# Layer norms by halves of the tokens around the stage boundaries of a transformer kernel

**Profile.** How to read it: one execution, slowest core, us unless ns; L and a number is a source line. 1 busy time by engine, 2 the same in 40 slices (tenths; PEclk the granted TensorE clock), 3 DMA queues, 4 the chain that set the end, 5 groups by cost and what they waited for, 6 DMA issues and landing times.

```text
span 2974.8 us, 49206 instructions
## 1 busy us (share of the span) xinstructions
PE 2894.4 (97%) x20320; PEld 2398.0 (81%) x20320; DVE 1173.3 (39%) x1488; ACT 1134.2 (38%) x1324; POOL 826.9 (28%) x312
## 2 busy tenths in 40 slices
PE   8999999999999999999999999999999999999997
PEld 6787887787888888788788887888888788788886
DVE  3645653532332243443622324322253343632225
ACT  3557555322333335432333323333245432333324
POOL 4122222311011644261001153101535252011053
PEclk9999999999999999999999999999999999999999
DMA  4121111222222332101122242222332100122233
GB/s 180 43 78 58 58 43 72 85 99 87 99 90 108 131 119 86 58 2 36 66 98 99 99 142 88 100 98 99 141 108 100 58 16 30 57 99 99 98 128 114
DMA packets 36537, 257.74 MB, mean 87 GB/s; under 512 B 4080, under 2 KB 4128, under 8 KB 6432
## 3 DMA queue, kind: packets, MB, share of 16 engines
q1 hardware_dynamic: 34848, 249.71, 23.6%
q0 software_dynamic: 1536, 5.83, 0.6%
HBM read 253.36 MB, written 2.16 MB: 86 GB/s over the span
## 4 chain that ended last, share of the span: by engine, by line
PE 91%; DVE 4%; ACT 2%; issue 2%; POOL 2%; DMA 0%; ACTq 0%; DVEq 0%; POOLq 0%
PE ps L2239 49%; PE ps L1739 6%; PE ps L1694 5%; PE ps L1731 4%; PE ps L2373 3%; PE ps L2425 3%; PE ps L1038 2%; PE ps L2284 2%; PE ps L1024 1%; PE ps L1825 1%; POOL wl L1344 1%; PE ps L1810 1%; PE ps L1796 1%; PE ps L1749 1%; PE ps L573 1%
## 5 line engine op out<-in xcount | busy, mean ns | idle before, releaser
L1344 POOL TENSOR_TENSOR wl<-raw,wh 128x2048 fp32r<-128x2048 f32 x114 | 523.5, 4592 | 727.0 <-ACT wh L1950 726.7
L2239 PE MATMUL ps<-xh,wh 128*128 128x512 f32 x1584 | 623.3, 394 | 7.7 <-DVE wl L2060 4.8
L2239 PE MATMUL ps<-xl,wh 128*128 128x512 f32 x1584 | 618.1, 390 | 0.0
L2239 PE MATMUL ps<-xh,wl 128*128 128x512 f32 x1584 | 617.7, 390 | 0.0
L1950 ACT ACTIVATE wh<-raw 128x2048 fp32r<-128x2048 f32 x224 | 427.5, 1908 | 378.3 <-PE ps L2239 309.7
L2060 DVE TENSOR_TENSOR wl<-raw,wh 128x2048 fp32r<-128x2048 f32 x112 | 285.9, 2553 | 554.7 <-ACT wh L1950 552.0
L1915 POOL TENSOR_TENSOR hl<-hf,hh 128x1024 f32 x44 | 105.8, 2405 | 969.5 <-ACT hh L1960 969.5
L2239 PEld LDWEIGHTS ps<-xh,wh 128*128 128x128 f32 x1584 | 297.7, 188 | 74.7 <-DVE wl L2060 6.5
L2239 PEld LDWEIGHTS ps<-xh,wl 128*128 128x128 f32 x1584 | 298.1, 188 | 63.1
L2239 PEld LDWEIGHTS ps<-xl,wh 128*128 128x128 f32 x1584 | 298.0, 188 | 60.2
L2239 PE MATMUL ps<-hh,wh 128*128 128x512 f32 x704 | 276.9, 393 | 1.6 <-POOL wl L1344 1.2
(11 more groups left out here) (368 smaller groups left out, 4647.8 us busy)
## 6 DMA issues: line engine op xcount, KB each, us to landing
raw<-stream SPq DMA_DIRECT2D x232, 1024.0 KB, 4.8
btw<-bias_rows POOLq DMA_DIRECT2D x2, 1536.0 KB, 8.2
x<-x_in SPq DMA_DIRECT2D x4, 512.0 KB, 5.5
out<-x SPq DMA_DIRECT2D x4, 512.0 KB, 2.6
sgp<-sg POOLq DMA_DIRECT2D x2, 640.0 KB, 4.1
cst<-consts SPq DMA_DIRECT2D x1, 1156.0 KB, 9.0
c<-bias_consts SPq DMA_DIRECT2D x1, 1024.0 KB, 14.4
bt<-bias_rows POOLq DMA_DIRECT2D x2, 512.0 KB, 9.0
```

The lines of the kernel that those rows point to most:

```text
L1344: nc.gpsimd.tensor_tensor(wl[:, p, :], raw[:, p, :], wh[:, p, :].bitcast(F32), ALU.subtract).then_inc(s["chunk_lo"], 1)
L2239: mm = te.matmul(dst, wslice(w, k), r(k), start=(start and m == 0), stop=(stop and m == len(steps) - 1))
```

**Timings so far.**

- time, median of 3 (us): 2976.97 (2975.65 to 2977.07)
- profiled execution, time / span (us): 2976.7 / 2974.8
- mean granted TensorE clock: 0.988
- busy: TensorE, VectorE, ScalarE, GpSimd: 97%, 39%, 38%, 28%
- instructions: 49206

**Task.**

```python
def layer_norm(x, g, b):
    xf = x.astype(jnp.float32)
    mu = jnp.mean(xf, -1, keepdims=True)
    var = jnp.mean(jnp.square(xf - mu), -1, keepdims=True)
    return ((xf - mu) * lax.rsqrt(var + EPS_2) * g + b).astype(x.dtype)

for l in range(2):
    x = layer_norm(ALPHA * x + swiglu_half(x, ffn1_w1[l], ffn1_w3[l], ffn1_w2[l]), ln1_g[l], ln1_b[l])
    h = x @ w_in[l]
    ...
    mix = jnp.concatenate([out_a, out_b, out_c], axis=-1) @ w_out[l]
    x = layer_norm(ALPHA * x + mix, ln2_g[l], ln2_b[l])
    x = layer_norm(ALPHA * x + swiglu_half(x, ffn2_w1[l], ffn2_w3[l], ffn2_w2[l]), ln3_g[l], ln3_b[l])
```

**Modification.** The norm is split into tokens 0 to 255 (early) and 256 to 511 (late). The last output tile of an FFN stage (the last two of the mixer) is made in two halves in PSUM banks of their own; sums, columns, spread, centring, scaling and both parts of x follow for the early half and then for the late one. `first_two` walks both chunks through the early tokens first, and then through the late ones, with the late half's columns and spread between. GpSimd in place of VectorE subtracts for the lo part of the second of these chunks, in two halves, and for the first of them behind the mixer. The fillers (`busy`) are gone, a few sums of the last tile are taken in another way, and TensorE's loop over the two layers is unrolled in the program. The core of the diff (the waits' counts and the signal names are left out):

```diff
...
-        shift_ps, mean_ps, col_ps, rstd_ps = (ps[:, b, :] for b in (4, 5, 6, 7))
+        shift_ps = ps[:, 6, :]
+        COL_BANK = NORM_BANK = (6, 7)
+        LATE_BANK = {6: 5, 7: 4}
...
+            def rest_halves(l, w, n):
+                for h in range(2):
+                    if h:
+                        pool.wait_ge(s["chunk_hi"], n + 1)
+                    else:
+                        pool.wait_ge(s["half_hi"], l * 3 + w + 1)
+                        pool.wait_ge(s["chunk_lo"], n)
+                    c = slice(1024 * h, 1024 * h + 1024)
+                    gp.tensor_tensor(wl[:, 1, c], raw[:, 1, c], wh[:, 1, c].bitcast(F32), ALU.subtract).then_inc(*((s["chunk_lo"], 1) if h else (s["half_lo"], 1)))
...
+                root(0)
+                high(0, 0)
+                high(1, 0)
+                late_square(l, w, 7, lates)
+                half(chunk, 0)
+                high(2, 0)
+                half(chunk, 1)
+                high(3, 0)
+                root(1)
+                for k in range(4, KT):
+                    high(k, 0)
                 for k in range(KT):
-                    act.wait_ge(s["ln_scaled"], n * 8 + k + 1)
-                    ac.activation(xh[:, k, :], zn[:, k, :], ACT.Identity, bias=params[:, c + k:c + k + 1]).then_inc(s["ln_hi"], 1)
+                    high(k, 1)
...
-                dve.wait_ge(evac[1], n_evac(l, 1, off) + KT)
-
-            def rest_half(n, h):
-                c = slice(1024 * h, 1024 * h + 1024)
-                if h:
-                    dve.wait_ge(s["chunk_hi"], n + 1)
-                ve.tensor_tensor(wl[:, 1, c], raw[:, 1, c], wh[:, 1, c].bitcast(F32), ALU.subtract).then_inc(*((s["chunk_lo"], 1) if h else (s["apart_dve"], 1)))
-
-            def norm(l, w, last):
+
+                def late():
+                    dve.wait_ge(s["chunk_used"], c_no(l, off) + 16)
+                    ve.scalar_tensor_tensor(out=x[:, 7, 256:512], in0=ps[:, 4, 256:512], scalar=0.5 / ALPHA, in1=x[:, 7, 256:512], op0=ALU.mult, op1=ALU.add).then_inc(s["late_x"], 1)
+                norm(l, w, late)
...
+                columns(0)
+                if w == 1:
+                    late()
+                dve.wait_ge(s["early_wide"], n + 1)
+                for k in (0, 1):
+                    centre(k, 0)
+                    scaled(k, 0)
+                if w != 1:
+                    late()
+                low(0, 0)
+                low(1, 0)
+                for k in (2, 3):
+                    centre(k, 0)
+                    scaled(k, 0)
+                    low(k, 0)
+                columns(1)
+                centre(4, 0)
+                scaled(4, 0)
+                for k in range(5, KT):
+                    centre(k, 0)
+                    scaled(k, 0)
+                    low(k - 1, 0)
+                low(KT - 1, 0)
                 dve.wait_ge(s["ln_rstd"], n + 1)
-                scaled(0)
+                centre(0, 1)
+                scaled(0, 1)
                 for k in range(1, KT):
-                    centre(k)
-                    scaled(k)
-                    low(k - 1)
-                low(KT - 1)
+                    centre(k, 1)
+                    scaled(k, 1)
+                    low(k - 1, 1)
+                low(KT - 1, 1)
...
+                def last_tile(p, h, ks=range(11)):
+                    c = tokens_of(h)
+                    for k in ks:
+                        for a, (w_, r) in enumerate(((wh, hh), (wh, hl), (wl, hh))):
+                            mm = te.matmul(ps[:, 4 if h else 2, c], w_[:, p, k * P:(k + 1) * P], r[:, 11 * p + k, c],
+                                           start=(p == 0 and k == 0 and a == 0), stop=(p == 1 and k == 10 and a == 2))
+                    return mm
+                pe.wait_ge(s["chunk_lo"], n + 1)
+                last_tile(0, 0)
+                last_tile(0, 1).then_inc(s["chunk_used"], 1)
+                sums(l, w)
+                pe.wait_ge(s["chunk_lo"], n + 2)
+                last_tile(1, 0).then_inc(s["early_down"], 1)
+                last_tile(1, 1, range(5))
+                early_columns(l, w, (7,))
+                last_tile(1, 1, range(5, 9))
+                early_wide(l, w)
+                last_tile(1, 1, range(9, 11)).then_inc(s["chunk_used"], 1)
...
-                    for t in range(4):
-                        mm = te.matmul(dst[:, t * P:(t + 1) * P], lncol[:, m, t:t + 1].to_broadcast([P, P]), C("ident"), start=True, stop=True)
-                    mm.then_inc(s[name], 1)
-                busy(12)
...
+            def early_columns(l, w, tiles):
+
+                pe.wait_ge(s["early_square"], late_no(l, w) + len(tiles))
+                for k in tiles:
+                    by_token(0, 0, x[:, k, :], False, False)
+                    mm = by_token(0, 1, sqt[:, k % 2, :], False, k == 7)
+                mm.then_inc(s["early_columns"], 1)
+
+            def late_columns(l, w):
+
+                pe.wait_ge(s["ln_square"], (l * 3 + w) * 8 + 8)
+                for k in (6, 7) if w == 1 else (7,):
+                    by_token(1, 0, x[:, k, :], False, False)
+                    mm = by_token(1, 1, sqt[:, k % 2, :], False, k == 7)
+                mm.then_inc(s["ln_columns"], 1)
+
+            def spread_columns(h):
+
+                for m, c in ((0, 0), (3, 256)):
+                    for t in range(2):
+                        mm = te.matmul(ps[:, NORM_BANK[h], c + t * P:c + (t + 1) * P], lncol[:, m, 2 * h + t:2 * h + t + 1].to_broadcast([P, P]), C("ident"), start=True, stop=True)
+                return mm
+
+            def early_wide(l, w):
+
+                pe.wait_ge(s["early_column"], (l * 3 + w) * 4 + 4)
+                spread_columns(0).then_inc(s["early_wide"], 1)
+
+            def late_wide(l, w):
+
+                pe.wait_ge(s["ln_column"], (l * 3 + w) * 4 + 4)
+                spread_columns(1).then_inc(s["ln_rstd"], 1)
+
+            def first_two(l, off, w, ahead):
 
                 n = c_no(l, off)
                 for p in range(2):
                     pe.wait_ge(evac[p], n_evac(l, p, off))
                 pe.wait_ge(s["chunk_lo"], n + 1)
-
-                def products(p, k):
+                parts = l * 24 + w * 8
+
+                def products(p, k, h):
+                    t = tokens_of(h)
                     for j in range(2):
                         c = 256 * k + P * j
-                        for a, (w, r) in enumerate(((wh, xh), (wh, xl), (wl, xh))):
-                            mm = te.matmul(ps[:, 2 * p + j, :], w[:, p, c:c + P], r[:, k, :], start=(k == 0 and a == 0), stop=(k == KT - 1 and a == 2))
-                    if k == KT - 1:
+                        for a, (w_, r) in enumerate(((wh, xh), (wh, xl), (wl, xh))):
+                            mm = te.matmul(ps[:, 2 * p + j, t], w_[:, p, c:c + P], r[:, k, t], start=(k == 0 and a == 0), stop=(k == KT - 1 and a == 2))
+                    if k == KT - 1 and h:
                         mm.then_inc(s["chunk_used"], 1)
+
+                def second(k):
+                    if ahead is None or k == 4:
+                        pe.wait_ge(s["chunk_lo"], n + 2)
+                    elif k == 0:
+                        pe.wait_ge(s["half_lo"], ahead[0] * 3 + ahead[1] + 1)
+                        pe.wait_ge(s["late_x"], late_no(*ahead) + (2 if ahead[1] == 1 else 1))
+                    products(1, k, 0)
+                if ahead and ahead[1] == 1:
+                    pe.wait_ge(s["late_x"], late_no(*ahead) + 1)
                 for k in range(KT):
-                    ready(k)
-                    products(0, k)
-                    if k == 0:
-                        pe.wait_ge(s["chunk_lo"], n + 2)
-                    if k < 4:
-                        products(1, k)
-                for k in range(4, KT):
-                    products(1, k)
-
+                    pe.wait_ge(s["early_parts"], parts + k + 1)
+                    products(0, k, 0)
+                    if k >= 2:
+                        second(k - 2)
+                    if ahead and k == 3:
+                        late_columns(*ahead)
+                    if ahead and k == 5:
+                        late_wide(*ahead)
+                second(6)
+                second(7)
+                for k in range(KT):
+                    pe.wait_ge(s["x_parts"], parts + k + 1)
+                    products(0, k, 1)
+                    products(1, k, 1)
...
+                    regions = [(OUT_BANK[t], slice(0, 512))] if t < 6 else [(LATE_BANK[t] if half else OUT_BANK[t], tokens_of(half)) for half in halves]
+                    if n == OUT_HALVES.index((0, 6)):
+                        pe.wait_ge(evac[0], n_evac(l, 0, OFF_OUT) + 1)
                     for kk in ks:
                         k = OUT_K[h][kk]
                         if n == OUT_HALVES.index((1, 0)):
                             pe.wait_ge(s["mixed_lo"], l * 8 + 4 + kk + 1)
                         c = 512 * i + P * kk
```

(155 more changed lines are left out.)

83 lines of the change are left out of this document (36 added, 47 removed).

**Effect.** New time over old: 1.0283, so slower.

The changed kernel takes 3060.13 us (median of 4, 3059.56 to 3061.26) against 2976.31 us before: ratio 1.0283, 95% interval 1.0271 to 1.0296, 84 us slower. The profiled execution takes 3059.57 us with a span of 3057.9 us, and the mean granted TensorE clock is 0.971 (0.988 before).

What follows compares the result with a forecast made beforehand. TensorE, busy for 97% of the span, was taken to bound the kernel. Five times (4.7 - 0.8) = 19.5, about 5 for the first pair of chunks, -1 for the last norm: +23.5 us, 3000 us, range 2984 to 3014.

Steps and rivals of the forecast that it cites:

- The late release: Behind the first two chunks: chunk 0 free only 0.7 us before chunk 1, not 5.4, so each wait grows by 4.7 us.
- The norm by halves: At each norm: the gap of 9.4 us without a product becomes 8.6 us altogether, 0.8 us won.
- 2 for the gap: VectorE path from spread to first xl: six steps of 0.42 us, 2.5, less 0.7 of products behind the spread: 2 us.
- 2.6 for columns and spreads: At each norm: columns and spreads of both halves still cost TensorE time, 2.6 us by estimate.
- 2 for split products: At each norm: 162 products split in two, 0.119 us per 256 wide against 0.224 for 512, add about 2 us.
- The first terms: At each norm: 2 us for the gap proper, 2.6 for columns and spreads, about 2 for products split in two.
- both terms: At each norm: columns and spreads of both halves plus products split in two, 4.6 us forecast.
- about 2 us of waits: At each norm: VectorE's 1.27 us per half tile and chunk 1's rest on GpSimd behind ScalarE's rounding add about 2 us.
- GpSimd holds VectorE: Subtractions for xl may be held too; an addition on two SBUF operands took 4.59 us beside a GpSimd one.
- The first pair of chunks: The first two chunks that have no norm ahead: a loss of about 5 us.
- the end: The last norm, which ends the kernel: a gain of 1 us.

**Why the prediction was right in direction and wrong in size.**

I forecast 3000 us (2984 to 3014) for a kernel that went from 2976.3 to 3060.1 us: 23.5 us lost, where 84 were.

**The main cause.** At each stage boundary TensorE now goes through the first two weight chunks by halves of the tokens. That walk takes 34.4 us where it took 22.2 (means of the five behind a norm), and 62.9 us more over all six. The gap that the halves were to close gave back only 25.0 us in all, counted from the start of the last tile. Behind each walk comes a wait for the next chunk's weights, 28.0 us more in total. The stretches behind these waits lose 15 us more, of which unread products, put into the waits to keep the clock up, took back 13, and the kernel's end 2.9.

**The late release: right.** The forecast was that chunk 0, finished only 0.7 us before chunk 1, would lengthen each wait behind the walk by 4.7 us. The two traces show 4.7 (28.0 in six). With chunk 0 taken ahead of chunk 1 in the late half, and nothing else changed, five of the six waits were back at 1.1 to 1.45 us and the kernel took 3028.7 us, 31 us less. It is the largest effect of a single edit. It is not won for nothing: the six walks became 3.1 us longer.

**The norm by halves: the step that failed.** The forecast balanced a gap of 9.4 us before against 8.6 us after: 2 for the gap, 2.6 for columns and spreads, 2 for split products and about 2 for waits. That was to gain 0.8 us per norm.

The first terms held. At the first norm TensorE stands 2.0 us before the walk. The walk's own products and columns take 24.7 us at full clock, 3.0 more than the 21.7 before, and the early half's columns and spreads 1.7 us in the last tile, against 4.6 forecast for both terms. The term "about 2 us of waits" did not hold, and that is the step that failed. With the waits filled by products that nobody reads, so that the clock is full, the walk takes 31.6 us, which leaves 6.9 for waits. In the changed kernel it takes 34.3 us, 2.6 more by the slow clock: 9.5 us in place of 2. Counted from the start of the last tile the five norms lose 7.2 us each on average (60.9 us more in the five walks, 25.0 less ahead of them) where 0.8 was to be won. That is 40 of the 60 us that the forecast is short; 14 are the rest of the kernel, nearly all of it behind the waits, for which it had no term, and 4 the kernel's end.

Three causes were found, each by an edit of its own:

- GpSimd holds VectorE. Both of its half subtractions run beside VectorE's xl subtractions of tiles 2 and 3, which took 1.97 and 1.10 us. With GpSimd's work cut to 8 columns, which leaves most of that lo part out, they took 0.48 and 0.49 us, and the kernel 3043.6 us, 16.5 less (one run), a part of which can be clock. The prediction named this as something that may happen and gave it no price. The Trainium skill, in "SBUF — State Buffer", section "SBUF: two separate sides", says that a VectorE operation with two SBUF inputs and a GpSimd one that reads SBUF lock each other out for a whole instruction; the trace agrees, the second held operation ending 0.3 us after GpSimd's second half.
- An order that makes VectorE wait for TensorE. VectorE took the late half's columns ahead of tile 4, and TensorE only got to them behind its products with tile 3, so VectorE stood 3.07 us, and TensorE in turn 3.25 us before tile 4. With the columns behind tile 7 this wait was gone, 1.56 us of it came back at the late half, and the kernel took 3043.7 us, 16.5 less (one run). The prediction had followed the two queues side by side and never one that waits for the other.
- The clock. The change took away the fillers and put in waits, and the granted clock in the first norm's walk is 0.80 where it was 1.00. With unread products fitted into the same waits it was 1.00 again, and the kernel took 3033.2 us, 27 less. The prediction had no such term. A first set of such products, too long for the waits, brought the same clock and took 3063.5 us.

These do not add up: their edits save 31, 27, 16.5 and 16.5 us, 91 in all, more than the 84 that were lost. A wait removed from the walk also removes its slow stretch, and chunk 0 released early leaves TensorE with less work per tile than VectorE needs time for. Three of the four together (release, order and fillers) took 3019.9 us, where 2995 to 3005 were expected. What then remains is a walk of 33.7 us (mean of five) against 22.2, and no run took it apart. Its trace shows three parts: VectorE's pace in the late half, 1.25 us for each half tile against 0.7 us of products; GpSimd's hold on VectorE, which stayed in; and VectorE standing 3.81 us for the spread of the late columns, for which TensorE was still too late.

**What the loop gave.** The forecast took the five gaps as alike. In the kernel before TensorE stood 4.74 us ahead of the walk behind the third norm, where its loop over the layers comes round, and that walk had 6.2 us at 1.2 GHz and took 24.6 us where the other four took 21.7. With the loop unrolled in the changed kernel that stand is 1.98 us. This norm loses only 2.0 us, the other four 7.8 to 9.9. So some 6 us of what the change gave back do not come from the halves. That the unrolling did it was not tested alone.

**The first pair of chunks and the end.** The pair that has no norm ahead was forecast to lose 5 us; its walk and the wait behind it lose 6.6, before the slow clock. The end was forecast to gain 1 us and lost 2.9. Why was not looked into.

**What to carry to other kernels.**

To close a gap by splitting work, follow both queues through the whole stretch until they meet again, and ask of every step which engine it needs next: here, at the first norm, the time from the last tile to the walk shrank by 4.7 us and the walk grew by 12.5. When the order of products changes, look up when each operand's buffer is released, since the refill only hides under what is left. And waits scattered over TensorE's queue cost clock as well as time, so they are priced at full and at half clock before the fillers are taken out.

**What the runs showed of the hardware.**

A slow clock in a stretch that waits for another engine is more than half free. In the changed kernel's first walk 13.7 us ran at 1.2 GHz, and the walk shortened by only 2.6 us when it all ran at 2.4 GHz: its waits, 4.5 us before, grew to 6.9. With unread products in the six long waits behind the walks as well, the stretches behind these waits became 2.1 us shorter on average.

A 128x128 product of plain float32 operands goes as two records of 0.112 us, 0.225 us in all: the 514 fillers of the first, too long set appear as 1028 matmuls. A 128x256 product of rounded parts takes 0.119 us.

Splitting 512 wide products into two of 256 cost little by itself, 0.238 against 0.224 us.
